# Decoder block: first modulation summed on TensorE column tiles, by blocks of 512 columns, beside a first projection unit of 1536 columns

## The edit

- The 32 loads of the first modulation are kept at 1 MB, but each now carries four row groups by 512 columns of one section; both sections of a block of 512 columns come one after the other, four steps to a block.
- Each step is summed by 8 float32 matmuls into one bank: the stationary operand is a column of `cond` padded with zeros to 32 columns, and the four pairs (section, half of the row groups) write to four column tiles (partition groups 0, 32, 64, 96) of bank 6. VectorE adds the bias, and four matmuls against a two-column selector put a block's sums into columns.
- The first projection unit is 1536 columns wide, in six banks, with slots and loads of its own (16 loads of 0.75 MB, put between the modulation's from the fourth step on). Its chunk `i-4` is multiplied behind the modulation's step `i`. The remaining three units have 752 columns.
- The row scaling of `x` and half of the evictions of its transposes go from ScalarE to VectorE.
- The later halves of `w_ada` are spread anew: 16 beside unit 1, 24 beside units 2 and 3, 32 beside attention, 56 beside the branch and output products. The row reduction of section 2 goes from the last branch unit into the first output unit.
- The small loads (gains, sinks, router weights) are issued later.

```diff
-UW = PROJ // 4
+UW0 = 1536
+UW = (PROJ - UW0) // 3
...
+        cond_pad = proj[:, 0, D:D + KC * 32].rearrange("p (k m) -> p k m", m=32)
+        w0_slot = [ada_a[:, 0:UW0], ada_b[:, 0:UW0], part(at["ada_ring"], UW0)]
...
-            for n in range(2 * KC):
-                if n >= RING:
-                    sp.wait_ge(ada0_used, CREDIT + n - RING + 1)
-                k = n % KC
-                sp.dma_start(ring[:, n % RING, :], ada_v[:, k // 4, k % 4, (n // KC) * D:(n // KC + 1) * D]
-                             ).then_inc(landed[n % RING], 16)
+            def first_weights(k):
+                if k >= 3:
+                    sp.wait_ge(split_ok, k - 2)
+                sp.dma_start(w0_slot[k % 3], in_v[:, k // 4, k % 4, PROJ - UW0:PROJ]).then_inc(w0_landed[k % 3], 16)
+            for i in range(KC):
+                for s in range(2):
+                    n, o = 2 * i + s, s * D + i // 4 * 512
+                    if n >= RING:
+                        sp.wait_ge(ada0_used, i - 1)
+                    sp.dma_start(ring[:, n % RING, :].rearrange("p (j n) -> p j n", j=4), ada_v[:, i % 4, :, o:o + 512]
+                                 ).then_inc(landed[n % RING], 16)
+                if i >= 3:
+                    first_weights(i - 3)
+            for k in range(KC - 3, KC):
+                first_weights(k)
...
-            for n in range(8):
-                t, c_ = n // 4, n % 4
-                if n % 4 == 0:
-                    pe.wait_ge(xhat_ok, t + 1)
...
-            pe.wait_ge(ada0_used, CREDIT + KC)
-            reduce_to_columns(ada_a, 0, 0)
-            pe.wait_ge(ada0_used, CREDIT + 2 * KC)
-            reduce_to_columns(ada_b, 0, KC)
+            def modulation(i):
+                for s in range(2):
+                    n = 2 * i + s
+                    pe.wait_ge(landed[n % RING], 16 * (n // RING + 1))
+                for h in range(2):
+                    for s in range(2):
+                        for jj in range(2):
+                            j, o = 2 * h + jj, 32 * (2 * s + jj)
+                            mm = nc.tensor.matmul(bank[6][o:o + 32, :], cond_pad[:, 4 * (i % 4) + j, :],
+                                                  ring[:, (2 * i + s) % RING, j * 512:(j + 1) * 512],
+                                                  start=(i % 4 == 0 and h == 0), stop=(i % 4 == 3 and h == 1))
+                mm.then_inc(ada0_used, 1)
+            def modulation_columns(c_):
+                pe.wait_ge(rows_ok, c_ + 1)
+                rows = mod_rows[c_ % 2].rearrange("p (q j) -> p j q", j=4)
+                for j in range(4):
+                    o = 8 * c_ + 2 * j
+                    mm = nc.tensor.matmul(bank[7][:, o:o + 2], rows[:, j, :], mod_sel[:, :], start=True, stop=True)
+                mm.then_inc(cols_bank, 1)
+            def first_chunk(k):
+                pe.wait_ge(h_ready, k + 1)
+                pe.wait_ge(split_ok, k + 1)
+                for b in range(6):
+                    tokens, cs = slice(b // 3 * P, (b // 3 + 1) * P), slice(b % 3 * 512, (b % 3 + 1) * 512)
+                    hi, lo = hT_hi[:, k, tokens], hT_lo[:, k, tokens]
+                    nc.tensor.matmul(bank[b][:, :], hi, w0_hi[:, k % 2, cs], start=(k == 0), stop=False)
+                    nc.tensor.matmul(bank[b][:, :], lo, w0_hi[:, k % 2, cs], start=False, stop=False)
+                    mm = nc.tensor.matmul(bank[b][:, :], hi, w0_lo[:, k % 2, cs], start=False, stop=(k == KC - 1))
...
+            pe.wait_ge(silu_ok, 2)
+            for i in range(KC):
+                modulation(i)
+                if i == 2:
+                    x_transposed()
+                if i >= 4:
+                    first_chunk(i - 4)
+                if i % 4 == 3:
+                    modulation_columns(i // 4)
+            for k in range(KC - 4, KC):
+                first_chunk(k)
+            pe.wait_ge(unit_out, 4)
+            for k in range(KC):
+                chunk(KC, 1, k, UW)
...
-            for s, (acc, name) in enumerate(((ada_a, "a"), (ada_b, "b"))):
-                ve.wait_ge(in_bias[name], 16)
-                for k in range(KC):
-                    ve.wait_ge(landed[k % RING], 16 * (s * (KC // RING) + k // RING + 1))
-                    sum_piece(acc[:, :], ring[:, k % RING, :], column(k), ada0_used, s * KC + k)
...
+            for c_ in range(NC4):
+                ve.wait_ge(ada0_used, 4 * c_ + 4)
+                v_.tensor_tensor(mod_rows[c_ % 2], bank[6][:, :], mod_bias[c_], ALU.add).then_inc(rows_ok, 1)
+                ve.wait_ge(cols_bank, c_ + 1)
...
                 for k in range(4 * c_, 4 * c_ + 4):
                     v_.tensor_scalar(xT_raw[:, :, k, :], xT_raw[:, :, k, :], cols[:, C_A1, k:k + 1],
                                      cols[:, C_S1, k:k + 1], ALU.mult, ALU.add).then_inc(h_raw, 1)
+                h_remainder(4 * c_)
+                remainder_first(4 * c_)
+                for k in range(4 * c_ + 1, 4 * c_ + 4):
+                    h_remainder(k)
+                for k in range(4 * c_ + 1, 4 * c_ + 4):
+                    remainder_first(k)
...
-        ADA_ATT = ADA_SECTION // 2 + ADA_SECTION
+        ADA_PROJ = KC
+        ADA_ATT = ADA_PROJ + 24
```

More of the change, by code:

```diff
@@ L394, in attention_unit @@
                                          ).then_inc(ada_landed[h], 16)
[L396 to L400, removed]
-            def ada_beside(p):
[L403 to L408, removed]
+            with sp.Fori(0, 3) as u:
+                attention_unit(u, 4, 1)
+            bias_row(ada_a, "a", 2, 3)
+            with sp.Fori(3, 4) as u:
+                attention_unit(u, 2, -3)
+            def ada_beside(p):
+                for g in (2 * p - 4, 2 * p - 3):
+                    if 0 <= g < 2 * KC and g % 4 < 3:
+                        ada_half(ADA_BRANCH + 3 * (g // 4) + g % 4)
+                    elif g >= 2 * KC:
+                        if g == 2 * KC:
+                            bias_row(ada_b, "b", 5, 4)
+                        ada_half(3 * ADA_SECTION + g - 2 * KC)
             for nu in range(4):
@@ L450, in load_quad @@
                         if first and s == 0 and e == 1:
-                            for n in range(4 * ADA_SECTION - 3, 4 * ADA_SECTION):
+                            for n in range(4 * ADA_SECTION - 4, 4 * ADA_SECTION):
                                 ada_half(n)
@@ L586, in chunk @@
                     t, cb = b // 2, b % 2
-                    if k == 0 and not (isinstance(unit, int) and unit == 0):
+                    if k == 0 and not (isinstance(unit, int) and unit == 1):
                         pe.wait_ge(unit_out, unit * 4 + (b - 3))
@@ new lines, in modulation_columns, with x_transposed @@
+            def modulation_columns(c_):
+                pe.wait_ge(rows_ok, c_ + 1)
+                rows = mod_rows[c_ % 2].rearrange("p (q j) -> p j q", j=4)
+                for j in range(4):
+                    o = 8 * c_ + 2 * j
+                    mm = nc.tensor.matmul(bank[7][:, o:o + 2], rows[:, j, :], mod_sel[:, :], start=True, stop=True)
+                mm.then_inc(cols_bank, 1)
+            def x_transposed():
+                pe.wait_ge(consts, 2)
+                for n in range(8):
+                    t, c_ = n // 4, n % 4
+                    if n % 4 == 0:
+                        pe.wait_ge(xhat_ok, t + 1)
+                    if n >= 6:
+                        pe.wait_ge(xT_out, n - 5)
+                    for j in range(4):
+                        mm = nc.tensor.transpose(bank[n % 6][:, j * P:(j + 1) * P], chunk_cols(x_raw[:, t, :], c_, j),
+                                                 ident[:, :])
+                    mm.then_inc(xT_bank, 1)
@@ new lines, in first_chunk @@
+            def first_chunk(k):
[7 more added lines that the diff above has]
+                    mm = nc.tensor.matmul(bank[b][:, :], hi, w0_lo[:, k % 2, cs], start=False, stop=(k == KC - 1))
+                    if b == 5:
+                        mm.then_inc(split_used, 1)
+                    elif k == KC - 1 and b % 2 == 0:
+                        mm.then_inc(unit_bank, 1)
@@ new lines, in _ @@
+            pe.wait_ge(silu_ok, 2)
[12 more added lines that the diff above has]
+                chunk(KC, 1, k, UW)
+                if k == KC // 2:
+                    pe.wait_ge(k_norm, 1)
+                    for t in range(NT):
+                        mm = nc.tensor.transpose(bank[6][:, t * P:(t + 1) * P], kn[:, t, 0:2 * HD], ident[:, :])
+                    mm.then_inc(kT_bank, 1)
@@ L764, in _ @@
                     chunk(K_OUT + KC * u, OUT0 + u, k, GW)
+                    if u == 0 and k == 2:
+                        pe.wait_ge(ada_used, CREDIT + 3 * ADA_SECTION)
+                        pe.wait_ge(bias_out, 1)
+                        reduce_to_rows(ada_a, [(4 + q, q) for q in range(4)])
             X1_ORDER = ((0, 0), (1, 0), (0, 1), (1, 1), (0, 2), (0, 3), (1, 2), (1, 3))
@@ L997, in _ @@
```

(146 more changed lines are left out.)

150 lines of the change are left out of this document (75 added, 75 removed).

## The program it belongs to

```python
cond = silu(c)
sh1, sc1, gt1, sh2, sc2, gt2 = split(cond @ w_ada + b_ada, 6)      # 2048 wide each
h = rms_norm(x, ln1_g) * (1 + sc1) + sh1
proj = h @ w_in                                # 3792 columns of q, k, v and indexer, then 4096 of gates
oa, ob = swa_attention(...), dsa_attention(...)  # 16 heads each; ob picks 64 keys with the indexer
merged = sigmoid(ga) * (oa @ w_branch_a) + sigmoid(gb) * (ob @ w_branch_b)
x = x + gt1 * (merged @ w_out)
h = rms_norm(x, ln2_g) * (1 + sc2) + sh2
x = x + gt2 * hier_moe(h)                      # 32 experts, all of their weights (403 MB) are read
```

## The kernel as it stood

| | |
|---|---|
| median (lowest to highest) | 1740.37 us (1739.27 to 1742.18) |
| the profiled execution: time, span | 1732.99 us, 1731.2 us |
| busy: PE, VectorE, ScalarE | 1358.5, 728.4, 376.8 us |
| moved from and to HBM | 609.25 MB, mean 352 GB/s |
| GB/s in slices of 43 us, from the start | 370 401 261 316 272 296 323 189 182 207 218 226 246 303 306 236 331 318 316, then 21 slices, 20 of them at 421 to 426 |
| PE busy, in tenths of the same slices | 1159999999999999998 987767767768777677778776 |

### One profiled run, no edit

How to read it: one execution, slowest core, us unless ns; L and a number is a source line. 1 busy time by engine, 2 the same in 40 slices (tenths; PEclk the granted TensorE clock), 3 DMA queues, 4 the chain that set the end, 5 groups by cost and what they waited for, 6 DMA issues and landing times.

```text
span 1731.2 us, 18858 instructions
## 1 busy us (share of the span) xinstructions
PE 1358.5 (78%) x6888; PEld 771.1 (45%) x6888; DVE 728.4 (42%) x970; ACT 376.8 (22%) x666; POOL 41.7 (2%) x72
## 2 busy tenths in 40 slices
PE   1159999999999998987767767768777677778776
PEld 1158887899998876862212212212122112122111
DVE  7887788988876987851001001101010010011101
ACT  3034554355554333421100100100001001001000
POOL 3000000300000000000000000000000000000000
PEclk9569999999999999989899988988888899898998
DMA  9978889556666886977999999999999999999996
GB/s 370 401 261 316 272 296 323 189 182 207 218 226 246 303 306 236 331 318 316 424 425 425 424 425 423 423 425 425 425 423 425 421 426 424 426 424 426 425 424 274
DMA packets 114454, 609.25 MB, mean 352 GB/s; under 512 B 17350, under 2 KB 17350, under 8 KB 60358
## 3 DMA queue, kind: packets, MB, share of 16 engines
q1 hardware_dynamic: 106920, 603.66, 87.9%
q10 hardware_dynamic: 7460, 4.56, 0.9%
HBM read 606.08 MB, written 2.10 MB: 351 GB/s over the span
## 4 chain that ended last, share of the span: by engine, by line
PE 47%; DMA 38%; DVE 8%; issue 3%; ACT 3%; SPq 2%; DVEq 0%; POOL 0%; ACTq 0%
DMA arena<-in_w_gate_up 17%; DMA arena<-in_w_up 10%; PE bank L575 8%; PE bank L871 7%; PE bank L577 7%; PE bank L576 7%; DMA arena<-in_w_ada 5%; PE bank L902 4%; DMA arena<-in_w_down 4%; DVE arena L1262 4%; PE bank L823 3%; PE bank L920 3%; SPq L430 1%; PE bank L716 1%; PE bank L560 1%
## 5 line engine op out<-in xcount | busy, mean ns | idle before, releaser
L871 PE MATMUL bank<-arena 128*32 128x512 f32 x2048 | 393.5, 706 | 174.3 <-DMA arena<-in_w_gate_up 95.6
L575 PE MATMUL bank<-w_hi,hT_hi 128*128 128x512 f32 (+2 forms) x832 | 316.9, 381 | 14.0 <-DVE w_lo L1250 11.1
L576 PE MATMUL bank<-w_hi,hT_lo 128*128 128x512 f32 (+2 forms) x832 | 308.9, 371 | 0.0
L577 PE MATMUL bank<-w_lo,hT_hi 128*128 128x512 f32 (+2 forms) x832 | 308.6, 371 | 0.0
L871 PEld LDWEIGHTS bank<-arena 128*32 128x32 f32 x2048 | 87.1, 125 | 471.9 <-DMA arena<-in_w_gate_up 172.9
L975 ACT ACTIVATE w_hi<-arena 128x1024 fp32r<-128x1024 f32 (+1 forms) x208 | 207.1, 1005 | 275.6 <-PE bank L577 247.9
L1250 DVE TENSOR_TENSOR w_lo<-arena,w_hi 128x1024 fp32r<-128x1024 f32 (+1 forms) x208 | 239.8, 1155 | 64.1 <-ACT w_hi L975 62.9
L1262 DVE SCALAR_TENSOR_TENSOR arena<-arena,cond 128x1024 f32<-128x1024 f32 (+2 forms) x160 | 239.0, 1494 | 38.6 <-DMA arena<-in_w_ada 32.1
L902 PE MATMUL bank<-arena 128*32 128x512 f32 x1024 | 174.4, 698 | 56.2 <-DMA arena<-in_w_down 49.6
L575 PEld LDWEIGHTS bank<-w_hi,hT_hi 128*128 128x128 f32 x832 | 157.5, 189 | 42.2 <-issue 10.7
L576 PEld LDWEIGHTS bank<-w_hi,hT_lo 128*128 128x128 f32 x832 | 158.1, 190 | 19.5 <-issue 0.2
(11 more groups left out here) (179 smaller groups left out, 726.7 us busy)
## 6 DMA issues: line engine op xcount, KB each, us to landing
arena<-in_w_gate_up SPq DMA_DIRECT2D x128, 1024.0 KB, 20.1
arena<-in_w_up SPq DMA_DIRECT2D x128, 1024.0 KB, 21.1
arena<-in_w_down SPq DMA_DIRECT2D x128, 1024.0 KB, 20.3
arena<-in_w_ada SPq DMA_DIRECT2D x128, 512.0 KB, 4.5
arena<-in_w_ada SPq DMA_DIRECT2D x32, 1024.0 KB, 7.9
arena<-in_w_in SPq DMA_DIRECT2D x32, 948.0 KB, 6.7
arena<-in_w_in SPq DMA_DIRECT2D x32, 768.0 KB, 6.0
arena<-in_w_out SPq DMA_DIRECT2D x16, 1024.0 KB, 6.8
```

Of the source, the lines that this page charges most:

```text
L575: nc.tensor.matmul(out, hi, w_hi[:, s, cols_], start=start, stop=False)
L576: nc.tensor.matmul(out, lo, w_hi[:, s, cols_], start=False, stop=False)
L577: return nc.tensor.matmul(out, hi, w_lo[:, s, cols_], start=False, stop=stop)
L871: mm = nc.tensor.matmul(bank[b][e * CAP:(e + 1) * CAP, :], hG[:, 4 * c_ + j, o:o + CAP], piece_slot[s % ROWS][:, e, j * FE:(j + 1) * FE], ...
```

## Measured

The kernel needs nearly the same time, 0.41% more.

The changed kernel took 1745.31 us (median, 1742.87 to 1750.74) beside 1739.08 us of the kernel before in the same sessions: a ratio of 1.0041 with a 95% interval of 1.0023 to 1.0060. It is slower by about 6 us; the forecast was 1706 us. The profiled execution of the changed kernel took 1750.74 us (span 1748.9 us) and is the slowest of its seven, so the two traces stand 17.7 us apart where the medians stand 6.2 us apart: they are read for where the time goes, the medians for how much.

What follows compares the result with a forecast made beforehand. Transfers were to bound the first 100 us, PE then the stretch to the experts. Finishing 1536 columns near 143 instead of 179 us gains 36 us, less 2 us for later units and slower rows: 1706 us, range 1690 to 1727.

Steps and rivals of the forecast that it cites:

- the term for the later sums: Beside unit 1, sums of 1.28 us plus some 0.85 us per 2.1 us of PE, and slower 2 KB rows: 2 us off.
- the way to the end: From the projections to the kernel's end: the experts' stage does not change, so the gain should reach the end.
- The streamed start: First modulation with the first unit's products: 48.2 MB at 386 GB/s, 125 us; a step's PE 5.7 us, below 7.3 of transfers.
- the slow ending that was feared: PE at low clock through the light stream: a step takes 10 us, unit 0 ends near 195 us: 1756 us; slower 0.08.
- The first 1536 columns: End of the first projection unit: near 143 us instead of near 179 us before, 36 us earlier.

## Review

### Why the prediction was wrong

**Main cause.** The change wins about 30 us at the start and gives it back, and about 6 us more, mostly in two places where the later sums of `w_ada` now stand too densely: beside projection unit 1, which has 16 halves in 16 chunks of only 752 columns (before: 16 halves in 32 chunks of 948 columns), and beside the output product, 32 halves instead of 24. With 8 halves left out in each place the kernel took 1715.9 us instead of 1745.3 us; with 8 left out beside unit 1 alone 1732.4 us, beside the output product alone 1724.8 us. With the old start kept and only the later sums spread anew it took 1756.2 us against 1738.7 us of the kernel before.

**The step that failed** is the term for the later sums. The prediction took 2 us off, for unit 1 and slower rows together, because it compared VectorE's work with TensorE's (a sum of 1.28 us and a remainder of some 0.85 us beside 2.1 us of products). It did not follow the circle of the slots: a sum ends, its slot is asked for again, the half lands 4.8 us later (median of the output stage), and VectorE, which takes its instructions in the order of the program, holds back the low parts and the evictions behind the sum meanwhile. The loads of the weights stand behind the same waits in SyncE's queue: ScalarE waited 25.2 us for `w_out` in the changed kernel, and not at all in the same stage of the kernel before. In the trace two sums take about 7.5 us, TensorE's two chunks of the output product 5.4 us. The measured size of the term is about 29 us: 13 us beside unit 1, for which the 2 us stood, and 20.5 us beside the output product, for which nothing stood (29.4 us when both are thinned). Halving the bytes of these loads, with every sum kept, took the kernel to 1721.1 us, 24 us back; cutting the sums from 1024 to 64 columns, with every byte kept, to 1735.6 us, 9.7 us back. The two together are more than the 29.4 us, as both shorten one circle: by the medians the transfers are its larger part, VectorE's time the smaller but not a small one, and neither engine nor wires alone are the cause. A third slot, or a queue of their own for the halves, was not tried. Whether a landing is long because of bytes ahead in the queues or because of the latency of a load isn't separated by these runs; the mean rate of 295 GB/s from 660 to 700 us, beside 424 in the experts' stage, shows that the transfers were not at their full rate on average. The page "DMA: Bandwidth & Descriptors" of the Trainium skill, section "Anatomy of one DMA — SWDGE (gpsimd) path", splits the time of a transfer on that path into a fixed part and one that grows with the bytes; the loads here are issued by SyncE, and the trace agrees in kind, as halving 512 KB to 256 KB took the landing from 4.8 to 3.2 us and not to 2.4.

**A second gap: the way to the end.** The prediction let the gain reach the end because the experts' stage does not change. That stage is indeed the same (960.5 and 961.7 us), but the output product in front of it had been given a third more halves, and the prediction has no term for it. In the traces the stretch lost 16 us in the output units and 14 us from there to the experts.

**The clock on the way.** The idle times go with a loss beyond their length. TensorE waits 8.8 us for the change of output units and 7.0 us before the router, and from 760 to 790 us the granted clock is 0.50, the lower level of 1.2 GHz, where the kernel before had 0.77 in the same stretch (its router falls there) and 1.00 from 740 to 760 us. With the output product thinned the stretch from 700 to 720 us is granted 1.00, in the changed kernel 0.75. Changed kernel, then the thinned one, windows:

```profile
700.00:720.00 20.00, 14.14 (x54) 11.57 (x55) 17.09 (x20) 6.16 (x7) 0.00 (x0) 0.75 0.80 280
...
760.00:790.00 30.00, 22.01 (x94) 20.21 (x95) 13.91 (x57) 4.87 (x10) 0.70 (x1) 0.50 0.74 310
```

```profile
700.00:720.00 20.00, 20.00 (x89) 16.54 (x89) 17.13 (x16) 9.98 (x12) 0.00 (x0) 1.00 0.97 354
```

At the level of 0.50 a group of eight router products takes 1.76 us, at full clock 0.98 (changed kernel, then before):

```profile
764.88 1.76 PE L861 MATMUL bank<-w_route,arena 128*128 128x36 f32 x8
```

```profile
753.68 0.98 PE L786 MATMUL bank<-w_route,arena 128*128 128x36 f32 x8
```

So the 14 us between the output product and the experts divide in the traces: 7.0 us are the wait, and the router's products with the transposes between them last 16.8 us (760.6 to 777.4) instead of 9.2 (751.4 to 760.5), which is 7.7 us of low clock. The change of output units adds about 2 us to its 8.8, an estimate from ten products that follow each other every 0.43 instead of 0.23 us up to 710 us.

The Trainium skill describes this pattern in "TensorE: Matmul & The Clock Gate", section "HAM oscillation — how this bites in real kernels", for a wait for a DMA: the wait lowers the clock for the work behind it. The trace agrees, with 0.50 granted behind the 7.0 us, and from 705.9 to 710 us behind the 8.8 us. But the length of the last wait does not tell it all: with half the bytes TensorE waited only 2.0 and 1.2 us in these two places, and its groups of eight router products still took 1.76 us from 740 us on, though they had begun at full clock. With the output product thinned neither wait is left, and the groups took 0.98 us.

**What held.** The streamed start works as forecast in kind: it is paced by transfers, at 377 GB/s (forecast with 386; a step's loads are 2.9 MB, where the forecast counted 2.8); TensorE's clock stayed high in it (0.91 over the first 100 us), so the slow ending that was feared, a stream at the low clock with 1756 us, did not come about by that mechanism. The first 1536 columns were done at 151 us (forecast 143), about 30 us earlier than before (forecast 36); 3.8 of the 8 us are a wait for VectorE's low part behind the last modulation step. The 6 us that the gain falls short of the forecast would make up more than half of the 10 us that are left between the 1715.9 us with 8 halves left out in each place and the forecast of 1706 us; that was not tested. The 752-column units are not what makes the kernel slower: with 8 halves left out in each place it is 23 us faster than before with those same units.

### What to carry to other kernels

When work is moved out of a stage, list what has to be squeezed in elsewhere, and price each new place by the full circle of its buffer (sum, issue, landing, next sum) against the bottleneck's time per chunk, not by the busy time of the engine that does it. Background work that shares an engine and a load queue, both in order, with the critical path is free only as long as its data are there in time; once they come late, it stops everything queued behind it. A gain made early has to be followed through every stage up to the one that ends the kernel, above all through those whose load the change has raised.

### What was not expected of the hardware

TensorE's clock was at its lower level through the whole router stage of the changed kernel, behind an idle time of 7.0 us (30 us at 0.50, in which a group of eight matmuls of 36 columns took 1.76 us instead of 0.98). With half the bytes of the halves the idle time before the router was 1.2 us, and the same groups fell from full clock to 1.76 us within the stage, so in this trace a short wait was no protection. And the sum of the first modulation, 256 matmuls on 32-column tiles, kept TensorE busy for only 35.9 us, where the kernel before had VectorE busy for some 75 us with 32 sums of 2.36 us.
